# Combining expert outputs: two half-height gate matrices become two full-height ones padded with zeros

## The diff under test

`selT` becomes two matrices, one for each half h, each with all 288 tokens (288 elements instead of 256) and all 128 partitions, zero in the partitions of the other half. `sel_end` goes, its columns are now columns 256 to 287 of the two. L957's four products take all 128 partitions of `selT[h]` and of `y_s` instead of 64; the zeros cancel the other half's outputs. L960's two products are of the same size as before. ScalarE copies two pieces of 64x288 a block instead of one of 128x256 and two of 64x32, and GpSimd clears two pieces of 128x288 once instead of one of 128x256 and one of 128x64.

```diff
-        selT = area[:, 11776:11776 + NPT]
-        sel_end = carve(area, 11776 + NPT, 2, NS)
+        selT = [carve(area, 11776 + 288 * i, T) for i in range(2)]
...
                 for c in range(2):
                     for h in range(2):
-                        rows = slice(64 * h, 64 * h + 64)
-                        pe.matmul(bank[COMB_BANK[2 * c + h]][:, :], selT[rows, P * c:P * c + P], y_s[rows, :],
+                        pe.matmul(bank[COMB_BANK[2 * c + h]][:, :], selT[h][:, P * c:P * c + P], y_s[:, :],
                                   start=True, stop=True).then_inc(comb, 1)
                 for h in range(2):
-                    last = pe.matmul(bank[COMB_BANK[4]][32 * h:32 * h + 32, :], sel_end[:, h, :], y_s[:, :], start=True, stop=True)
+                    last = pe.matmul(bank[COMB_BANK[4]][32 * h:32 * h + 32, :], selT[h][:, 256:T], y_s[:, :], start=True, stop=True)
                 last.then_inc(comb, 1)
...
-            clear(selT)
-            clear(sel_end)
+            for i in range(2):
+                clear(selT[i])
...
-            for h in range(2):
-                copy(selT[64 * h:64 * h + NE, :], bank[5][0:NE, 0:NPT])
-                last = copy(sel_end[64 * h:64 * h + NE, h, :], bank[5][0:NE, NPT:T])
-            last.then_inc(selT_ready, 1)
+            copy(selT[0][0:NE, :], bank[5][0:NE, 0:T])
+            copy(selT[1][64:64 + NE, :], bank[5][0:NE, 0:T]).then_inc(selT_ready, 1)
...
-                copy(selT, bank[5][:, 0:NPT])
-                for h in range(2):
-                    last = copy(sel_end[64 * h:64 * h + 64, h, :], bank[5][64 * h:64 * h + 64, NPT:T])
-                last.then_inc(selT_ready, 1)
+                copy(selT[0][0:64, :], bank[5][0:64, 0:T])
+                copy(selT[1][64:128, :], bank[5][64:128, 0:T]).then_inc(selT_ready, 1)
```

## What the kernel has to compute

```
logits = h @ w_router + b_router
top_val, top_e = top_k(logits, 4); gates = softmax(top_val)
for each expert e, for the tokens xi that chose it:
    gate, up = split(xi @ w_gu[e] + b_gu[e])          # 1024 x 2048 weights
    gate = min(gate, 7); up = clip(up, -7, 7)
    y = ((up + 1) * gate * sigmoid(1.702 * gate)) @ w_down[e] + b_down[e]
    out[token] += y * gate_of(token, e)
```

## The kernel as it stood

| | |
|---|---|
| median of 3 runs | 1584.63 us (1581.84 to 1589.04) |
| the profiled execution | 1584.63 us, its span 1582.8 us |
| mean granted clock of TensorE | 0.958 |
| busy: TensorE, VectorE, ScalarE, GpSimd | 1421.2, 397.4, 258.5, 203.1 us |
| chain that ended last, by engine | TensorE 81%, VectorE 8%, issue 7%, ScalarE 2%, DMA 1% |
| read from HBM | 475.35 MB, 304 GB/s over the span |

### One profiled run, no edit

How to read it: one execution, slowest core, us unless ns; L and a number is a source line. 1 busy time by engine, 2 the same in 40 slices (tenths; PEclk the granted TensorE clock), 3 DMA queues, 4 the chain that set the end, 5 groups by cost and what they waited for, 6 DMA issues and landing times.

```text
span 1582.8 us, 24400 instructions
## 1 busy us (share of the span) xinstructions
PE 1421.2 (90%) x8993; PEld 715.2 (45%) x8994; DVE 397.4 (25%) x762; ACT 258.5 (16%) x567; POOL 203.1 (13%) x426
## 2 busy tenths in 40 slices
PE   7997789998886999999799899989989997999894
PEld 5786656776563333343244344333324442344331
DVE  1134534215425221211121121211112121122115
ACT  1124433113214111110010010101001010001002
POOL 2000000000113111121121111112112111111101
PEclk9999899999996999999899899989989998999998
DMA  8416367333874999996899999589999958999970
GB/s 274 132 59 216 107 235 247 108 114 136 296 301 177 404 405 409 417 414 249 326 408 416 403 415 417 210 344 403 417 394 414 417 214 325 409 417 415 411 307 30
DMA packets 117232, 483.21 MB, mean 305 GB/s; under 512 B 7963, under 2 KB 40899, under 8 KB 84099
## 3 DMA queue, kind: packets, MB, share of 16 engines
q1 hardware_dynamic: 115378, 475.36, 76.6%
q0 software_dynamic: 1664, 5.53, 1.0%
q10 hardware_dynamic: 48, 0.13, 0.0%
HBM read 475.35 MB, written 5.64 MB: 304 GB/s over the span
## 4 chain that ended last, share of the span: by engine, by line
PE 81%; DVE 8%; issue 7%; ACT 2%; DMA 1%; POOL 0%; DVEq 0%; SPq 0%; ACTq 0%; POOLq 0%; PEldq 0%
PE bank L999 32%; PE bank L1026 16%; PE bank L509 12%; PE bank L969 5%; PE bank L518 4%; PE bank L499 2%; DVE area L2219 1%; PE bank L1010 1%; DVE area L2216 1%; DVE area L2222 1%; PE bank L992 1%; PE bank L1014 1%; PE bank L823 1%; DMA ring<-in_w_mo 1%; ACT area L1353 1%
## 5 line engine op out<-in xcount | busy, mean ns | idle before, releaser
L999 PE MATMUL bank<-ring,area 128*64 128x512 f32 x1728 | 397.9, 615 | 4.3 <-issue 4.3
L999 PEld LDWEIGHTS bank<-ring,area 128*64 128x64 f32 x1728 | 135.8, 142 | 252.0 <-issue 247.6
L2215 DVE TENSOR_SCALAR area<-bank 128x512 f32<-128x512 f32 x35 | 24.2, 692 | 848.5 <-PE bank L999 848.5
L1353 ACT ACTIVATE area<-bank 128x512 f32<-128x512 f32 (+7 forms) x305 | 131.8, 455 | 461.3 <-PE bank L1026 228.4
L1026 PE MATMUL bank<-ring,area 128*64 128x512 f32 x768 | 170.1, 595 | 0.0
L509 PE MATMUL bank<-ring 128*128 128x288 f32 x640 | 162.0, 411 | 8.0 <-PE bank L509 4.2
L509 PEld LDWEIGHTS bank<-ring 128*128 128x128 f32 x640 | 121.3, 192 | 46.7 <-issue 13.3
L1696 ACT ACTIVATE area<-area 128x512 f32<-128x512 f32 x35 | 22.0, 629 | 585.5 <-DVE area L2215 585.5
L999 PE MATMUL bank<-area 128*64 128x512 f32 x512 | 115.3, 597 | 0.0
L2202 DVE TENSOR_TENSOR area<-area,bank 128x512 f32<-128x512 f32 (+1 forms) x180 | 110.4, 677 | 8.0 <-PE bank L957 8.0
L1301 POOL COPY area<-area 128x3 f32 x35 | 6.6, 188 | 788.0 <-PE bank L1014 786.9
(11 more groups left out here) (208 smaller groups left out, 1027.9 us busy)
## 6 DMA issues: line engine op xcount, KB each, us to landing
ring<-in_w_gu SPq DMA_DIRECT2D x192, 1024.0 KB, 10.6
ring<-in_w_down SPq DMA_DIRECT2D x96, 1024.0 KB, 12.9
area<-in_w_gu SPq DMA_DIRECT2D x64, 1024.0 KB, 10.8
area<-in_w_down SPq DMA_DIRECT2D x32, 1024.0 KB, 16.3
ring<-in_w_in SPq DMA_DIRECT2D x12, 1024.0 KB, 10.1
ring<-in_w_mkv SPq DMA_DIRECT2D x8, 1024.0 KB, 10.3
ring<-in_cache_k SPq DMA_DIRECT2D x16, 512.0 KB, 5.1
ring<-in_cache_v SPq DMA_DIRECT2D x16, 512.0 KB, 5.7
```

The costliest lines, as they stand in the source:

```text
L999: last = pe.matmul(bank[1 + j][64 * h:64 * h + 64, :], xgT[:, k, :], w[:, D * j + 512 * h:D * j + 512 * h + 512], start=False, stop=(k == ...
L1353: return act.activation(out, in_, ACT.Copy, scale=scale)
```

## Measured

Change in run time: +2.4%.

| | before | changed |
|---|---|---|
| median | 1583.24 us (4 runs, 1579.88 to 1589.04) | 1622.42 us (4 runs, 1615.44 to 1627.84) |
| profiled execution, span | 1582.8 us | 1618.4 us |
| mean granted clock of TensorE | 0.958 | 0.966 |

The ratio is 1.0244, with a 95% interval of 1.0208 to 1.0280: 33 to 44 us slower, against 48.0 forecast. A second measurement against 17 runs of the kernel before gave 1.0260 (1.0236 to 1.0284), 37 to 45 us. So the time lies in the range, and the sign and the mechanism in TensorE's queue are as forecast. The sum is 8 to 9 us too large: 48.0 against 39.2 between the medians here and 40.1 in the second measurement. 1632.6 us as such lies above both intervals.

What follows compares the result with a forecast made beforehand. It took the order of TensorE's queue in the expert part as the bound: 34 blocks x 1.37 = 46.6, last block 1.1, final combine 0.3, so 48.0 us on 1584.6, giving 1632.6 us, range 1618 to 1643.

Steps and rivals of the forecast that it cites:

- TensorE's queue is the clock, with VectorE level at one place: Expert part: TensorE's order sets the time; at L1010 VectorE's chain is level, hiding at most 0.15 us of a longer combine.
- Eight records run two at a time on half the rows and one at a time on all: L957's products: four pairs at 0.43 us become eight single records, 3.44 us instead of 1.72, 1.72 us more.
- The loads stay hidden: L957's 192 ns weight loads hide behind the matmul ahead; rival, loads not hidden: 55 us more, 1688 us, chance 3%.
- a free switch: Around L957 and L960: if entering whole-array tiling were free, the sum would be up to 7 us lower.
- The two waits in the tail: L1014 and L969 no longer wait for VectorE's additions: 0.19 us a block saved, bounds 0 and 0.3.
- the combine's growth: Per block, from the first L957 to the first L1010: 4.6 us instead of 3.04, 1.56 us more.
- The ends: Last block 1.1 us more, with L1026 starting 5.9 us after L957; final combine 0.3 us more.
- What costs nothing: ScalarE's two copies for three and GpSimd's larger clears fall in idle time and add nothing.
- Nothing absorbed: Gaps between blocks keep their length, so added time is paid in full; rival, all absorbed: 1585 to 1588 us, chance 4%.
- partly absorbed: Rival: waits inside L999 and gaps shrink, perhaps 12 us in all; 1619 to 1628 us, chance 11%.
- The transfers: Groups of four blocks: same bytes in more time, DMA share falling from 0.96 to about 0.92, so transfers can't get worse.

Runs made afterwards that it cites:

- e6: The kernel before with the second step of VectorE's chain done twice, once into unused memory: 1596.56 us against 1583.42.
- e3: The kernel before with TensorE signalling VectorE when bank 1 is finished, a step ahead of bank 2: 1571.19 us, ratio 0.992.
- e1: The changed kernel's tables, copies and clears, but each of the four products on its own 64 partitions: 1584.22 us against 1582.59 for the kernel before.
- e9: The changed kernel with a product of 8 columns ahead of each of the four full-height products: 1689.68 us, ratio 1.0685.
- e10: The kernel before with a product of 8 columns ahead of each of its four half-height products: 1625.54 us, ratio 1.0258.
- e5: The changed kernel with each of the four full-height products issued twice: 1769.31 us.
- e8: The kernel before with three further copies of the second step of VectorE's chain, into unused memory: 1675.79 us, ratio 1.0588.

## Review

### Why the prediction held, point by point

- **TensorE's queue is the clock, with VectorE level at one place.** Held. e6 shows that VectorE's chain did set the combine's length in the kernel before, e3 that it lay 0.14 us above TensorE's own pace.
- **Eight records run two at a time on half the rows and one at a time on all.** Held: 3.70 us against 1.99, the combine 4.61 against a forecast of 4.6, and e1 takes all of it back. The loads stay hidden: eight records come 0.44 us apart. Nor does the switch of shape come free in the changed kernel: L958 starts 857.72 - 854.09 = 3.63 us after L955, 0.19 above eight records of 0.43, just as L960 stood 0.19 above four pairs, so the 7 us of a free switch did not come.
- **The two waits in the tail.** Held, but mis-sized: 0.29 us went, I had taken 0.19 with a bound of 0.3. Over 34 blocks that is 3.4 us less; the combine's growth, 1.59 a block on average instead of 1.56, takes 1 us of it back.
- **The ends.** Right to a few tenths: in the last block L1024 starts 6.0 us after L955 (forecast 5.9), and from the final combine's start to the span's end pass 22.4 us instead of 22.2 (forecast 0.3 more).
- **What costs nothing.** Held (e1). ScalarE's copies take 0.08 us more.
- **Nothing absorbed.** This step failed, by 7.6 us, and with it most of the 8 to 9 us: the range had room for it, the sum had put it at nothing. The rival "partly absorbed" was right in kind: 4.5 us in gaps and, less surely, 3.1 in gate and up. That a gap lasts as long as ever held in the loop; between written-out blocks the jump itself was shorter behind a longer block. So the saving was not where I had put it: the waits inside L999 stayed at 4.3 us and the loop's gaps kept their length; the written-out groups gave it back.
- **The transfers.** This step failed too, at no cost. The DMA share of a group of four was to fall to 0.92 and stayed at 0.97 with 391 GB/s. In 123.13 us at 390 GB/s pass 48.0 MB, less than the 50.3 MB of four experts; in 128.39 us at 391 GB/s pass 50.2. The kernel before fell behind in such a group and caught up in those of five blocks, where 356 GB/s over 149 us are 53.0 MB; the changed one just keeps up. The conclusion, that transfers don't hold TensorE more than before, held.

### What to carry to other kernels

Products that use half of the array's rows and lie in different halves ran beside each other here; padding them with zeros to full height doubled their time, and neither the duration of one record nor the number of instructions shows it, only the length of the merged row does. Before counting an added time, look at what its engine waited for behind it: here 0.43 us a block of waiting for VectorE went away, and an earlier signal takes the same 0.43 us from the kernel before, for a gain of 11 us. Instructions can have a price apart from their duration, here through the jumps between blocks: 16 small ones a block cost 42 us, as much as the full-height products. And the same idle time is not equally dear everywhere: 1.8 us a block of waiting took the clock down with it.

### What the runs showed of the hardware that was not expected

- A code of 16 more instructions in each block of TensorE's stream brought 22 gaps between the 35 blocks instead of 11 or 12, the new ones of about 2 us, at two different combines (e9, e10), and with long products as with tiny ones (e5). A taken jump on TensorE's queue lasted from 0.3 to 7.0 us over these kernels, one not taken 0.08, and up to some 3.5 us of it were covered by products already queued.
- With an idle time of 1.87 us in the middle of each block the lower clock came behind it in most: 31 stretches at the lower clock in the experts of e8 where the kernel before has 9. Gaps of 1.64 to 1.99 us ahead of a block in the changed kernel had no slow stretch behind them (14.29 us each), and of two gaps of 2.50 us in the kernel before one had, so the length of one idle time alone does not decide it; what else does is open.
- Whole-array float32 products of 512 columns kept 0.43 us from start to start in all 36 combines, the first step of each apart, with a duration of 592 ns where half-height ones in pairs had 589.
